# Moving the modulation's matrix-vector product from the scan stage into the first feed-forward stage

## What was changed

The pieces of `ada_w` leave the scan. The plan of the first feed-forward puts one of them behind each of its own pieces, 48 behind the first 48 of 66, through the same four raw buffers. VectorE handles a modulation piece after it has split the ordinary pieces up to two ahead; TensorE sums a group one piece later than VectorE could, and the two accumulators now lie in the buffer `gb1`.

```diff
-    def plan(self, name, W, n_rows, n0, n1, split=True):
+    def plan(self, name, W, n_rows, n0, n1, split=True, between=None):
...
+                if between:
+                    other, piece = between.pop(0)
+                    self.plans.setdefault(other, []).append(len(self.pieces))
+                    self.pieces.append(piece)
...
-    for g in range(12):
-        st.plan(("ada", g), I["ada_w_2"][0], D, g * 512, g * 512 + 512, split=False)
     st.plan("wo", I["rwkv_w_o"][0], D, 0, D)
+
+    ada = [(("ada", g), (I["ada_w_2"][0], 256 * n, 128, 2 * n, 2, g * 512, 512, False))
+           for g in range(12) for n in range(4)]
...
-                st.plan((n, i, g), I[key][i], D, g * 512, min(g * 512 + 512, 2816))
-        st.plan(("down", i), I["ffn_w_down"][i], 2816, 0, D)
+                st.plan((n, i, g), I[key][i], D, g * 512, min(g * 512 + 512, 2816), between=ada)
+        st.plan(("down", i), I["ffn_w_down"][i], 2816, 0, D, between=ada)
...
-        def cast(upto):
-            while done[0] < min(upto, N_PIECES):
-                c = done[0]
+        def cast(first, n):
+            while done[0] < min(turn_of[first] + n, len(in_turn)):
+                c = in_turn[done[0]]
                 done[0] += 1
                 if c not in split_at:
...
-                ahead(c + 1 + AHEAD)
+                ahead(c, 1 + AHEAD)
...
-    acc = f("acc", 136, 512)
...
-        def total(ga):
-            b, before = banks.take(("ada", ga), ("ada sum", ga))
-            for what in before:
-                on_pe.wait_ge(*at(*what))
-            on_pe.wait_ge(*at("ada used", st.plans["ada", ga][0][2][3]))
-            for j in range(4):
-                t = pe.matmul(b[:, j:j + 1], acc[:, j * 128:(j + 1) * 128], ones1, start=True, stop=True)
-            t.then_inc(*up("bank full", "ada", ga))
...
-                ga, i = divmod(6 * g + li - 1, 4)
-                if i == 3:
-                    total(ga)
...
-                ada(6 * g + li - 1)
...
+    accs = [gb1[:, 0:512], gb1[:, 512:1024]]
+    ADA_FIRST = {("gate", g): 8 * g for g in range(6)}
+    ADA_FIRST.update({("up", g): 8 * g + (4 if g < 5 else 2) for g in range(6)})
+    ADA_FIRST["down"] = 44
+
+    def pe_ada(pe, on_pe, m):
+        ga, i = divmod(m - 1, 4)
+        if i == 0 and 1 <= ga <= 12:
+            ga -= 1
+            b, before = banks.take(("ada", ga), ("ada sum", ga))
+            for what in before:
+                on_pe.wait_ge(*at(*what))
+            on_pe.wait_ge(*at("ada used", st.plans["ada", ga][3]))
+            for j in range(4):
+                t = pe.matmul(b[:, j:j + 1], accs[ga % 2][:, j * 128:(j + 1) * 128], ones1, start=True, stop=True)
+            t.then_inc(*up("bank full", "ada", ga))
+
+    def dve_ada(dve, on_dve, m):
+        ga, i = divmod(m, 4)
+        if ga < 12:
+            c = ada_order[m]
+            acc = accs[ga % 2]
+            on_dve.wait_ge(*at(f"w in {c % 4}", c))
+            for k in range(2):
+                x = silu_c[:, 2 * i + k:2 * i + k + 1]
+                if i + k == 0:
+                    if ga == 0:
+                        on_dve.wait_ge(*at("silu c"))
+                    if ga >= 2:
+                        on_dve.wait_ge(*at("bank full", "ada", ga - 2))
+                    t = dve.tensor_scalar(acc, raw_of(c)[:, k, :], x, None, ALU.mult)
+                else:
+                    on_dve.wait_ge(*at("dve step", "ada", ga, 2 * i) if k else at("ada used", ada_order[m - 1]))
+                    t = dve.scalar_tensor_tensor(acc, raw_of(c)[:, k, :], x, acc, ALU.mult, ALU.add)
+                t.then_inc(*(up("ada used", c) if k else up("dve step", "ada", ga, 2 * i)))
+        if i == 3 and 1 <= ga <= 12:
+            ga -= 1
+            col = stacks["adab"][1] + 4 * ga
+            on_dve.wait_ge(*at("bank full", "ada", ga))
+            dve.tensor_tensor(mod[:, 4 * ga:4 * ga + 4], banks["ada", ga][:, 0:4], vec2[:, col:col + 4],
+                              ALU.add).then_inc(*up("ada sum", ga))
+            if ga == 11:
+                for at_, col, name in ((304, 8, "n1"), (312, 32, "n2")):
+                    a = stacks[name][1]
+                    on_dve.wait_ge(*at("ada sum", 11))
+                    dve.scalar_tensor_tensor(small[:, at_:at_ + 8], mod[:, col:col + 8], 1.0, vec2[:, a:a + 8],
+                                             ALU.add, ALU.mult).then_inc(*up("ada done", name))
+
+    def ada_beside(ada_part, eng, on, i, where):
+        if i:
+            return None
+        return lambda n: ada_part(eng, on, ADA_FIRST[where] + n)
...
+                    ada_beside(pe_ada, pe, on_pe, i, ("gate", g)))
...
-            evac_gemm("F", ("gate", i, g), rest, nothing)
-            evac_gemm("F", ("up", i, g), rest, prod)
+            evac_gemm("F", ("gate", i, g), rest, nothing, ada_beside(dve_ada, dve, on_dve, i, ("gate", g)))
+            evac_gemm("F", ("up", i, g), rest, prod, ada_beside(dve_ada, dve, on_dve, i, ("up", g)))
...
-        on_sp.wait_ge(*at("v normed dve", NG - 1))
+        on_sp.wait_ge(*at("bank full", "ada", 11))
...
-        fetch(st.plans["ada", 0][0][2][0])
+        fetch(st.plans["wo"][0][2][0])
```

More of the change, by code:

```diff
@@ L220, in program @@
     split_order = sorted(split_at)
-    ada_pieces = {c for g in range(12) for c in st.plans["ada", g][0][2]}
+    ada_order = [c for g in range(12) for c in st.plans["ada", g]]
+    ada_pieces = set(ada_order)
+    in_turn = [c for c in range(N_PIECES) if c not in ada_pieces]
+    turn_of = {c: n for n, c in enumerate(in_turn)}
     def raw_of(c):
@@ L270, in subtracter, with rest @@
         done = [0]
-        def rest(upto):
-            while done[0] < min(upto, N_PIECES):
-                c = done[0]
+        def rest(first, n):
+            while done[0] < min(turn_of[first] + n, len(in_turn)):
+                c = in_turn[done[0]]
                 done[0] += 1
@@ L1053, in dve_scan @@
         on_dve.wait_ge(*at("bank full", "bonus", KD - 1))
-        on_dve.wait_ge(*at("silu c"))
         dve.memset(ones1, 1.0)
@@ L1076, in first @@
                 dve.copy_predicated(sets[g][q]["XT"], mk(M1T), sets[g][q]["AT"]).then_inc(*up("xt first", g, q))
[L1078 to L1102, removed]
         c8, q8 = Yc.rearrange("p (h x) -> p h x", h=8), Sq.rearrange("p (h x) -> p h x", h=8)
@@ L1207, in act_gated @@
         on_act.wait_ge(*at("y full", NG - 1))
-        cast(st.plans["wo"][0][2][0] + AHEAD)
+        cast(st.plans["wo"][0][2][0], AHEAD)
         for ft in range(KD):
@@ L1215, in dve_gated @@
         on_dve.wait_ge(*at("y full", NG - 1))
-        rest(st.plans["wo"][0][2][0] + AHEAD)
+        rest(st.plans["wo"][0][2][0], AHEAD)
         for ft in range(KD + 1):
@@ L1243, in pe_ffn @@
             pe_gemm(pe, on_pe, "F", ("gate", i, g), lambda k: (hh[0][:, k, :], hh[1][:, k, :]),
-                    lambda k: ("x split", "norm", b, k), lambda gi, q: [("gate silu", i, 4 * g + q)])
+                    lambda k: ("x split", "norm", b, k), lambda gi, q: [("gate silu", i, 4 * g + q)],
+                    ada_beside(pe_ada, pe, on_pe, i, ("gate", g)))
             pe_gemm(pe, on_pe, "F", ("up", i, g), lambda k: (hh[0][:, k, :], hh[1][:, k, :]),
-                    lambda k: ("x split", "norm", b, k), lambda gi, q: [("ffn prod", i, 4 * g + q)])
+                    lambda k: ("x split", "norm", b, k), lambda gi, q: [("ffn prod", i, 4 * g + q)],
+                    ada_beside(pe_ada, pe, on_pe, i, ("up", g)))
         pe_gemm(pe, on_pe, "T", ("down", i), lambda k: (a2[0][:, k, :], a2[1][:, k, :]),
-                lambda k: ("x split", "ffn", i, k), lambda gi, q: [("post prod", FFN_NEXT[i], gi, q)])
+                lambda k: ("x split", "ffn", i, k), lambda gi, q: [("post prod", FFN_NEXT[i], gi, q)],
+                ada_beside(pe_ada, pe, on_pe, i, "down"))
     def act_ffn(act, on_act, i, cast):
@@ L1252, in act_ffn @@
         act_rows(act, on_act, b, ffn_rows, lambda tt: [("x added", b, tt)])
-        cast(st.plans["gate", i, 0][0][2][0] + AHEAD)
+        cast(st.plans["gate", i, 0][0][2][0], AHEAD)
         act_parts(act, on_act, b, hh, lambda ft: vec(f"ng{i}2", ft))
@@ L1278, in dve_ffn @@
         dve_rows(dve, on_dve, b, ffn_rows, o_prev, x_free=x_free)
-        rest(st.plans["gate", i, 0][0][2][0] + AHEAD)
+        rest(st.plans["gate", i, 0][0][2][0], AHEAD)
         dve_parts(dve, on_dve, b, hh, lambda ft: vec(f"ng{i}2", ft))
@@ L1300, in nothing @@
                 pass
-            evac_gemm("F", ("gate", i, g), rest, nothing)
-            evac_gemm("F", ("up", i, g), rest, prod)
+            evac_gemm("F", ("gate", i, g), rest, nothing, ada_beside(dve_ada, dve, on_dve, i, ("gate", g)))
+            evac_gemm("F", ("up", i, g), rest, prod, ada_beside(dve_ada, dve, on_dve, i, ("up", g)))
         evac_gemm("T", ("down", i), rest,
-                  dve_post(dve, on_dve, FFN_NEXT[i], ("down", i), ffn_rows, [("x split", "ffn", i, NF - 1)]))
```

(22 more changed lines are left out.)

## The program it belongs to

```python
mod = jax.nn.silu(c) @ ada_w[l] + ada_b[l]          # ada_w: (1024, 6144)
sh1, sc1, g1, sh2, sc2, g2 = [m[:, None, :] for m in jnp.split(mod, 6, axis=-1)]
...
def _swiglu(x, w_gate, w_up, w_down):               # widths 1024, 2816, 1024
    return (jax.nn.silu(x @ w_gate) * (x @ w_up)) @ w_down
```

## The kernel as it stood

| what | value |
|---|---|
| median of 3 runs | 3866.59 us (3866.22 to 3867.75) |
| profiled execution | 3845.11 us, span 3843.3 us |
| TensorE / VectorE / ScalarE / GpSimd busy, share of the span | 94% / 53% / 34% / 21% |
| chain that ended last, share of TensorE / VectorE | 86% / 9% |
| scan with its modulation | about 340 to 815 us |
| gate and up of the first feed-forward | about 896 to 1136 us |

### One profiled run, no edit

The page is one execution under the profiler, slowest core; times in us unless marked ns, Lnnn a source line. Parts: engine busy times, 40 slices in busy tenths (PEclk is TensorE's granted clock), DMA queues, the critical chain, the costliest instruction groups (busy, mean ns, idle before and its releaser), DMA issues.

```text
span 3843.3 us, 44509 instructions
## 1 busy us (share of the span) xinstructions
PE 3599.3 (94%) x17636; PEld 2988.7 (78%) x17636; DVE 2037.1 (53%) x4109; ACT 1313.2 (34%) x2117; POOL 790.2 (21%) x492
## 2 busy tenths in 40 slices
PE   6778988988999898999899999999999999999999
PEld 5456888877888777888766787888888888888887
DVE  5785545454332534332676466867757035555555
ACT  3343333333322424222444324343525232222222
POOL 0000010000000110000020023435353554444443
PEclk8888889889999979999988999999999999999999
DMA  3012111122332312332210234444444465656654
GB/s 103 29 51 66 50 50 50 52 97 83 98 99 93 104 55 84 97 99 88 78 57 1 83 108 146 164 149 158 152 157 173 143 212 188 191 188 208 193 187 139
DMA packets 192210, 434.96 MB, mean 113 GB/s; under 512 B 18114, under 2 KB 59330, under 8 KB 189955
## 3 DMA queue, kind: packets, MB, share of 16 engines
q1 hardware_dynamic: 181762, 398.54, 32.6%
q0 software_dynamic: 10240, 33.56, 2.3%
HBM read 362.84 MB, written 69.21 MB: 112 GB/s over the span
## 4 chain that ended last, share of the span: by engine, by line
PE 86%; DVE 9%; ACT 2%; issue 1%; POOL 1%; DMA 0%; DVEq 0%; SPq 0%; ACTq 0%
PE bank L321 19%; PE bank L2356 18%; PE bank L2063 17%; PE bank L324 13%; PE bank L2154 4%; PE bank L898 2%; PE bank L908 2%; PE bank L850 1%; PE bank L1687 1%; PE bank L862 1%; DVE acc L1090 1%; POOL etl L2052 1%; PE bank L432 1%; PE bank L1628 1%; DVE mix L729 1%
## 5 line engine op out<-in xcount | busy, mean ns | idle before, releaser
L280 DVE TENSOR_TENSOR wl<-raw,wh 128x1024 fp32r<-128x1024 f32 (+3 forms) x239 | 293.9, 1233 | 687.6 <-ACT wh L265 687.5
L265 ACT CAST wh<-raw 128x1024 fp32r<-128x1024 f32 (+3 forms) x239 | 246.9, 1036 | 673.0 <-PE bank L321 356.9
L2399 DVE TENSOR_TENSOR coefl<-gl,coefh 128x512 fp32r<-128x512 f32 x128 | 312.4, 2441 | 262.3 <-ACT coefh L2379 262.1
L2063 PE MATMUL bank<-peerhh,eth 128*128 128x512 f32 x1024 | 402.5, 393 | 9.4 <-POOL etl L2052 9.4
L2052 POOL TENSOR_TENSOR etl<-eu,eth 128x1024 fp32r<-128x1024 f32 x128 | 320.3, 2502 | 442.2 <-ACT eth L2048 442.0
L2063 PE MATMUL bank<-peerhh,etl 128*128 128x512 f32 x1024 | 398.9, 390 | 0.0
L2063 PE MATMUL bank<-peerhl,eth 128*128 128x512 f32 x1024 | 398.5, 389 | 0.0
L2356 PE MATMUL bank<-vsh,coefh 128*128 128x512 f32 x1024 | 398.3, 389 | 0.0
L2356 PE MATMUL bank<-vsl,coefh 128*128 128x512 f32 x1024 | 398.3, 389 | 0.0
L2356 PE MATMUL bank<-vsh,coefl 128*128 128x512 f32 x1024 | 398.3, 389 | 0.0
L2415 POOL TENSOR_TENSOR vsl<-vb,vsh 128x1024 fp32r<-128x1024 f32 x128 | 307.7, 2404 | 376.5 <-ACT vsh L2377 376.5
(11 more groups left out here) (551 smaller groups left out, 7481.9 us busy)
## 6 DMA issues: line engine op xcount, KB each, us to landing
eu<-in_peer_u SPq DMA_DIRECT2D x128, 512.0 KB, 3.7
vb<-in_peer_v SPq DMA_DIRECT2D x128, 512.0 KB, 4.0
acts<-eg POOLq DMA_DIRECT2D x128, 256.0 KB, 2.3
coefs<-stage SPq DMA_DIRECT2D x16, 2048.0 KB, 7.3
gd<-coefs SPq DMA_DIRECT2D x16, 2048.0 KB, 10.8
gl<-acts SPq DMA_DIRECT2D x128, 256.0 KB, 4.2
raw<-in_ada_w SPq DMA_DIRECT2D x48, 512.0 KB, 3.9
raw<-in_ffn_w_gate SPq DMA_DIRECT2D x44, 512.0 KB, 3.7
```

Source lines behind the costliest of these rows:

```text
L265: act.copy(parts_of(c)[0], raw_of(c)).then_inc(*up("w rounded", c))
L280: dve.tensor_tensor(lo, raw_of(c), hi.bitcast(F32), ALU.subtract).then_inc(*up("w split", c))
L2063: t = pe.matmul(b, tb[un][:, k * 128:(k + 1) * 128], peer_h[hn][:, k, :], start=k == 0 and i == 0, stop=k == 7 and i == 2)
L2399: dve.tensor_tensor(Cb[j % 4][1], gl[j % 5], Cb[j % 4][0].bitcast(F32), ALU.subtract).then_inc(*up("coef split", j))
```

## On the chip

Change in run time: +1.8%.

The changed kernel takes 3932.51 us (median of 4 executions, 3931.21 to 3937.4) against 3866.4 us (now the median of 4): 1.0183 times as long, with a 95% interval of 1.0155 to 1.0211. It is slower by 66 us.

What follows compares the result with a forecast made beforehand. The prediction took TensorE to bound both the scan and gate and up. From 3866.6 us it took off 45 for the scan and added 158 for the loop: about 3980 us, between 3915 and 4035.

Steps and rivals of the forecast that it cites:

- the loop: Gate and up: modulation and ordinary pieces alternate over four raw buffers, so each load waits on VectorE's work; TensorE starves, 158 us.
- a turn: Gate and up: load, rounded copy, subtraction, two accumulations and semaphores take 9.1 us, more than TensorE's 5.45 us a piece.
- The estimated 5: Gate and up: landing of a load takes about 5 us with two loads at once, against 3.9 us of landing otherwise.
- The loss: Gate and up: about 45 turns of 3.6 us, less 5 us, give 158 us; 110 us at turn 8.0, 200 at 10.
- pieces split in advance: Gate and up: pieces already split take 5 us off the time TensorE starves.
- A falling clock: Gate and up: a lower TensorE clock hides in the idle time or pushes towards the upper end; no separate size.
- the scan's gain: Scan: removing TensorE's waits for the accumulator gains 30 us, clock and queueing 15 us more, 45 us in all.
- The 15 us for the clock: Scan: 15 us gained as the clock falls less often and level results no longer queue behind VectorE's accumulation.
- the sums as merely moved: Scan: the column sums, 17.2 us of overlapping matmuls, mostly move out rather than being saved.

## Review

### Why the prediction was right, and where a term of it was off

The prediction was a slower kernel, 3980 us between 3915 and 4035; measured were 3932.5 us, inside the range and 48 us below the forecast: the scan gave back 40 us more than forecast, and the loop cost 11 us more. The main cause of the measured outcome is the loop that the change builds in the first feed-forward: the next modulation load waits for an accumulation on VectorE, an ordinary load is issued behind it, and VectorE comes to its next accumulation only when it has split the piece of that ordinary load. With nothing changed but the order of two steps of VectorE there (accumulate first, split the next ordinary piece second) the kernel took 3784.6 us, 148 us less, and gate and up 249 instead of 389 us.

- That modulation and ordinary pieces form a loop through the four raw buffers was right. The prediction put a turn at 9.1 us from a landing of about 5, copy, subtraction and accumulations; the chain of waits shows 9.15 (0.41 until the second load is issued, 4.96 until its copy, 1.07, 1.15 and 1.56), and 9.18 is the mean of 45 turns. The estimated 5 rested on no row with two loads at once, so that it came out this near was in part luck. TensorE needs 5.45 us a piece, and it has no part in the chain that sets the time of gate and up. The wait is not for bandwidth: with the order turned round DMA moved 188 GB/s in that stage, against 115.
- The loss was forecast at 158 us and is 169: 149 in gate and up and 19 in down. With the order turned round 157 us of it go, and the last 12 us are close to the 11.3 us of column sums, which a busy TensorE then has to take on. In the changed kernel the sums hide in TensorE's idle time: 45 turns of 9.18 less 5.45 us are 168 us. The prediction put a turn 3.6 us above TensorE's time and took 5 us off for pieces split in advance.
- A falling clock inside the loop was left open between hidden and harmful. TensorE was idle for 91.5 us of gate and up at a clock of 0.87, and its busy time was 297.5 us, against 249 with the order turned round. The loop sets the stage's time, so the lower clock fills part of the idle time.
- The mis-sized term is the scan's gain: forecast 45 us (30 of waits, 15 for clock and queueing), measured 85 us ahead of the feed-forward. The 15 us for the clock were the term that failed. Keeping the weights in the scan, but with two accumulators and each sum one level later, shortened the scan from 488 to 416 us; 23 us of that were idle time, and 49 us were the same matmuls at a clock of 0.99 instead of 0.88. Twelve short waits, 32.6 us in all, thus cost more through what ran after them than by themselves. That run took away TensorE's waits for the accumulator and VectorE's waits for the sums together, so the two are not told apart; TensorE's other idle time did not shrink, it rose from 15.0 to 24.6 us. The rows of the kernel before had the size: 475 us of scan at a mean clock of 0.89 are about 475 x 0.11 = 52 us below full clock, and the estimate took under a third of that.
- In the changed kernel the scan itself got 92 us shorter (488.1 to 396.4): the 72 us of that run, and 19 us more with the sums and accumulations gone altogether. The prediction counted the sums as merely moved, so that like for like its 45 us stand against 72.
- A smaller step was not foreseen: behind the projections' weights the stream now goes on with `wo`, where modulation pieces, which are not split, stood before. So the look-ahead makes ScalarE and VectorE split two pieces of `wo` before they start the scan, and the loads of these are issued only at 325.0 us. TensorE's longest wait at the scan's start grew from 7.0 to 17.4 us, and the scan's first transpose came at 343.2 instead of 332.8 us. These two lines are the waits of ScalarE and of TensorE there, in the kernel after (total us, times, longest):

```profile
ACT wh L274 <- DMA raw<-in_rwkv_w_o: 14.9, 2, 14.6
...
PE bank L870 <- DVE XT L1071: 18.2, 2, 17.4
```

It is in the 85 us already, which would be about 95 without it; that was read from the trace and not tried alone.

With the measured terms the sum is 3866.6 - 85 + 169 + 3 = 3954 us, the 3 us for all that follows. The 21 us to the measured time are those by which the profiled execution of the kernel before was below its median. In which stage its executions differ is open; the stretch behind the first feed-forward, whose work is the same in all kernels here, took from 2570.2 to 2589.5 us in the five profiled ones.

The Trainium skill, "Perfetto Trace Analysis", section "Optimization Strategy", says that the same gap coming back again and again on the engine that should be saturated can mean too few buffers. This case's trace shows such gaps (26 waits of TensorE for split pieces in gate and up, 59.9 us), and a loop over four buffers behind them; the run with another order on VectorE removed them with the same four buffers.

### What to carry to other kernels

Two streams that share a ring of buffers in fixed turns are coupled: whoever frees late delays the other's next load. Before work is moved into a stage with spare engines, follow one buffer round (free, issue, land, each step, free again), add up that turn and divide it by the pieces that it spans; the result has to be below what the bottleneck needs for a piece, however idle the engines look. Here it was 9.2 us over one piece, and about 4.6 with the order turned round, against 5.45 us. And where a stretch's granted clock is below 1.00, price a wait of TensorE by the matmuls behind it too: here 49 us of clock came back with waits of 32.6 us.

### What the runs showed of the hardware

The price of short waits was not expected. In the kernel before, with waits for the accumulator that add up to 32.6 us, the longest 6.2 us, the scan ran at a mean clock of 0.88 of full speed (2.4 GHz), with stretches at the lower level of 1.2 GHz, a window of 16 us at 0.50 among them in which TensorE was busy all the time. With two accumulators and each sum one level later it ran at 0.99, worth 49 us. The Trainium skill, "TensorE: Matmul & The Clock Gate", section "HAM oscillation — how this bites in real kernels", tells a like thing of matmuls between waits for loads: the array falls back to its lower clock and the next matmuls start slow. The traces here agree, for waits on another engine, by the mean clock of 0.88 with these waits and 0.99 without them.

Two loads of 512 KB, the second issued 0.41 us behind the first, do not take twice the time: in gate and up of the changed kernel a second load landed 4.8 to 4.9 us after its issue (medians of the up and the gate pieces), where these pieces took 3.6 and 3.7 us one at a time in the kernel before.
